# A mixture-of-experts layer: experts in groups of four with 32 slots each, weights through a ring of five 4 MB buffers

**Profiler page.** One profiled execution on the slowest core, in us unless ns is written; L12 is line 12 of the kernel. 1 busy time (PEld: TensorE's weight loads), 2 busy tenths in 40 slices (PEclk: granted clock), 3 DMA queues, 4 the chain that ended last, 5 costly groups with the idle time before them and its releaser, 6 DMA issues.

```text
span 2084.1 us, 29978 instructions
## 1 busy us (share of the span) xinstructions
PE 2029.4 (97%) x12969; PEld 1501.9 (72%) x12969; DVE 676.2 (32%) x916; ACT 615.6 (30%) x725; POOL 9.4 (0%) x41
## 2 busy tenths in 40 slices
PE   7999999999999999999799999999999999999997
PEld 7999999999999999999745555355554455553552
DVE  4433566446555545544301011111011110111112
ACT  5333543345564333434311111111111111111112
POOL 1000000000000000000000000000000000000000
PEclk9999999999999999999899999999999999999999
DMA  7556555454445666568779999999999999999973
GB/s 235 182 182 192 171 162 162 143 182 122 122 139 175 191 188 194 183 206 283 282 299 383 387 385 429 385 387 386 387 418 395 382 392 386 386 426 386 390 305 156
DMA packets 202618, 580.79 MB, mean 279 GB/s; under 512 B 14420, under 2 KB 174632, under 8 KB 177208
## 3 DMA queue, kind: packets, MB, share of 16 engines
q1 hardware_dynamic: 202552, 579.82, 73.6%
HBM read 577.70 MB, written 2.10 MB: 278 GB/s over the span
## 4 chain that ended last, share of the span: by engine, by line
PE 94%; DVE 2%; DMA 1%; ACT 1%; SPq 1%; issue 0%; DVEq 0%; ACTq 0%
PE ps L986 21%; PE ps L635 13%; PE ps L636 13%; PE ps L637 13%; PE ps L959 11%; PE ps L1004 11%; PE ps L970 5%; PE ps L994 1%; PE ps L769 1%; DMA at<-in_w_in_dram 1%; PE ps L745 1%; PE ps L701 0%; DVE wlo L1368 0%; PE ps L715 0%; PE ps L987 0%
## 5 line engine op out<-in xcount | busy, mean ns | idle before, releaser
L1368 DVE TENSOR_TENSOR wlo<-at,whi 128x2048 fp32r<-128x2048 f32 x156 | 357.0, 2291 | 313.4 <-ACT whi L1090 313.3
L986 PE MATMUL ps<-at,at 128*64 128x512 f32 x1024 | 445.1, 592 | 2.6 <-DVE at L1667 1.4
L987 PE MATMUL ps<-at,at 128*64 128x512 f32 x1024 | 445.2, 592 | 0.0
L635 PE MATMUL ps<-hThi,whi 128*128 128x256 f32 x1408 | 394.2, 280 | 1.1 <-DVE wlo L1368 1.1
L636 PE MATMUL ps<-hTlo,whi 128*128 128x256 f32 x1408 | 392.4, 279 | 0.0
L637 PE MATMUL ps<-hThi,wlo 128*128 128x256 f32 x1408 | 392.4, 279 | 0.0
L1090 ACT ACTIVATE whi<-at 128x2048 fp32r<-128x2048 f32 x156 | 298.0, 1914 | 257.6 <-PE ps L637 211.0
L986 PEld LDWEIGHTS ps<-at,at 128*64 128x64 f32 x1024 | 140.0, 137 | 293.5 <-issue 293.5
L637 PEld LDWEIGHTS ps<-hThi,wlo 128*128 128x128 f32 x1408 | 267.0, 190 | 0.0
L635 PEld LDWEIGHTS ps<-hThi,whi 128*128 128x128 f32 x1408 | 264.6, 188 | 1.7 <-DVE wlo L1368 1.3
L636 PEld LDWEIGHTS ps<-hTlo,whi 128*128 128x128 f32 x1408 | 264.6, 188 | 0.0
(11 more groups left out here) (277 smaller groups left out, 2340.4 us busy)
## 6 DMA issues: line engine op xcount, KB each, us to landing
at<-in_expert_w_down_dram SPq DMA_DIRECT2D x64, 2048.0 KB, 11.1
at<-in_expert_w_up_dram SPq DMA_DIRECT2D x64, 2048.0 KB, 17.1
at<-in_expert_w_gate_dram SPq DMA_DIRECT2D x64, 2048.0 KB, 12.6
at<-in_w_in_dram SPq DMA_DIRECT2D x116, 1024.0 KB, 5.3
at<-in_w_out_dram SPq DMA_DIRECT2D x16, 1024.0 KB, 7.4
at<-in_w_br_moba_dram SPq DMA_DIRECT2D x8, 1024.0 KB, 5.8
at<-in_w_br_gla_dram SPq DMA_DIRECT2D x8, 1024.0 KB, 5.8
at<-in_w_br_nsa_dram SPq DMA_DIRECT2D x8, 1024.0 KB, 5.8
```

What stands on the lines that cost most here:

```text
L635: mm(o, ah, bh, start=start, stop=False)
L986: mm(ps[0:SLOTS, 0, :], xk, unit_g[u][:, j], start=k == 0, stop=k == KT - 1)
L987: a = mm(ps[SLOTS:P, 0, :], xk, unit_u[u][:, j], start=k == 0, stop=k == KT - 1)
L1368: v.tensor_tensor(wlo[:, slot], raw[:, rslot], whi[:, slot].bitcast(F32), ALU.subtract).then_inc(s_lo, 1)
```

**Timings so far.**

- median of 3 runs: 2080.24 us (2079.39 to 2083.51)
- profiled execution, span: 2084.1 us
- PE busy: 2029.4 us (97%)
- DVE busy, ACT busy: 676.2 us, 615.6 us
- DMA, whole span: 580.79 MB, mean 279 GB/s

**Reference program.**

```python
def hier_moe(h, rg_w, rg_b, re_w, re_b, w_gate, w_up, w_down):
    ...
    grp = jnp.argmax(g_logits, axis=-1)              # one of 4 groups
    ...
    top_v, top_i = lax.top_k(e_in, MOE_TOPK)         # 2 of its 8 experts
    w = jax.nn.softmax(top_v, axis=-1) * p_grp[:, None]
    ...
    def expert_block(args):
        toks, e = args
        xb = ht[toks]                                # w_gate, w_up: 2048 x 512, w_down: 512 x 2048
        return (jax.nn.silu(xb @ w_gate[e]) * (xb @ w_up[e])) @ w_down[e]
    ...
    y_rows = y_rows * row_w[:, None].astype(y_rows.dtype)
    y = jax.ops.segment_sum(y_rows, row_tok, num_segments=T)
```

**Modification.** Experts run in eight groups of four, with 32 slots each. A matmul of one expert writes 32 of the 128 output partitions, and four matmuls, one for each expert, stand side by side. Gate goes to one PSUM bank and up to another, so silu and the product come before the turn. The weights are cut in bays: a bay is a quarter of the rows of gate, up or down for four experts, 4 MB, loaded by four transfers of 1 MB (8 KB in each partition). Five buffers of 4 MB are used in a ring, each loaded again when TensorE has used the bay in it (`s_bay`). Gather and scatter use PSUM banks 6 and 7 in turn. An expert with over 32 tokens makes the loop run again.

```diff
-SLOTS = 64
-NPAIR = NE // 2
+SLOTS = 32
+QUAD = 4
+NQ = NE // QUAD
+GU_BAYS, DN_BAYS = 8, FT
+BAYS = GU_BAYS + DN_BAYS
+NBAY = NQ * BAYS
+NSLOT = 5
...
+            def load_bay_part(b, e):
+                n, i = divmod(b, BAYS)
+                slot = b % NSLOT
+                ex = QUAD * n + e
+                if i < GU_BAYS:
+                    src = (gate_v, up_v)[i % 2][ex, :, 4 * (i // 2):4 * (i // 2) + 4].rearrange("p j f -> p (j f)")
+                else:
+                    src = down_v[ex, :, i - GU_BAYS]
+                sp.dma_start(bay[slot][:, e], src).then_inc(s_land[slot], 16)
...
+            for b in range(NSLOT, NBAY):
+                sp.wait_ge(s_bay, b - NSLOT + 1)
+                for e in range(QUAD):
+                    load_bay_part(b, e)
...
+            def gate_up(q, n):
+                pe.wait_ge(s_xgA, q * (2 * NQ) + (2 * n + 2))
+                pe.wait_ge(s_xgD, q * (2 * NQ) + (2 * n + 2))
+                for i in range(GU_BAYS):
+                    w = landed(q, BAYS * n + i)
+                    for j in range(4):
+                        k = 4 * (i // 2) + j
+                        for e in range(QUAD):
+                            last = mm(ps[SLOTS * e:SLOTS * e + SLOTS, i % 2, :], xgT[:, k, SLOTS * e:SLOTS * e + SLOTS],
+                                      w[:, e, j * FF:j * FF + FF], start=k == 0, stop=k == KT - 1)
+                    last.then_inc(s_bay, 1)
...
+            def down(q, n):
+                pe.wait_ge(s_hm, q * NQ + (n + 1))
+                for j in range(DN_BAYS):
+                    w = landed(q, BAYS * n + GU_BAYS + j)
+                    for c in range(4):
+                        for e in range(QUAD):
+                            last = mm(ps[SLOTS * e:SLOTS * e + SLOTS, 2 + c, :], hmid[:, j, SLOTS * e:SLOTS * e + SLOTS],
+                                      w[:, e, c * W:c * W + W], start=j == 0, stop=j == FT - 1)
+                        if j == FT - 1 and c < 3:
+                            last.then_inc(s_dn, 1)
+                    last.then_inc(s_bay, 1)
...
+                gather(q, 0)
+                for n in range(NQ):
+                    gate_up(q, n)
+                    if n < NQ - 1:
+                        gather(q, n + 1)
+                    turn_mid(q, n)
+                    down(q, n)
+                    scatter(q, n)
```

More of the change, by code:

```diff
@@ L53 @@
 FT = FF // P
-SLOTS = 64
-NPAIR = NE // 2
+SLOTS = 32
[5 more added lines that the diff above has]
+NSLOT = 5
+SLOT_USES = [(NBAY - i + NSLOT - 1) // NSLOT for i in range(NSLOT)]
 W = 512
@@ L295, in build @@
         xgT = sm(0, 2048).rearrange("p (k s) -> p k s", k=KT)
-        osb = sm(2048, 2048)
-        gusb = sm(4096, 512)
-        hmid = sm(4608, 256).rearrange("p (j s) -> p j s", j=FT)
+        osb = [sm(2048 + W * i, W) for i in range(2)]
+        hs = sm(3072, W)
+        hmid = sm(3584, W).rearrange("p (j s) -> p j s", j=FT)
         Sb = sm(4864, 256).rearrange("p (a s) -> p a s", a=TT)
@@ L302, in build @@
         iota = sm(5632, SLOTS)
+        thr, over = sm(5664, 8), sm(5672, 8)
         posm = sm(5696, 64).rearrange("p (a e) -> p a e", a=TT)
@@ L322, in build @@
         M = sm(5380, 64).rearrange("p (a n) -> p a n", a=TT)
[L324 to L330, removed]
+        UN = QUAD * USIZE
+        REGION = (4, 2, 1, 0, 3)
+        bay = [ar(r * UN, UN).rearrange("p (e n) -> p e n", e=QUAD) for r in REGION]
+        gfb = sm(0, D)
+        ssfp = sm(3072, TT * 4).rearrange("p (a c) -> p a c", a=TT)
         s_x = [sem(f"s_x{t}") for t in range(TT)]
@@ L360, in build @@
         s_re, s_rex, s_M, s_pos, s_route = sem("s_re"), sem("s_rex"), sem("s_M"), sem("s_pos"), sem("s_route")
[L361 to L366, removed]
+        s_land = [sem(f"s_land{i}") for i in range(NSLOT)]
+        s_bay, s_xg, s_xgA, s_xgD = (sem(n) for n in ("s_bay", "s_xg", "s_xgA", "s_xgD"))
+        s_G, s_Sm, s_tr, s_hm, s_silu, s_mid, s_ST, s_STc = (
+            sem(n) for n in ("s_G", "s_Sm", "s_tr", "s_hm", "s_silu", "s_mid", "s_ST", "s_STc"))
         s_dn, s_osb, s_sc, s_add = sem("s_dn"), sem("s_osb"), sem("s_sc"), sem("s_add")
@@ L473, in _ @@
                 if i in (8, 11):
-                    load_down_half(0, 0, wd, (i - 8) // 3)
+                    for e in (0, 1) if i == 8 else (2, 3):
+                        load_bay_part(0, e)
+                if i == 13:
+                    load_bay_part(1, 2)
+                    load_bay_part(1, 3)
                 if i == 4:
@@ L479, in _ @@
                     sp.dma_start(rbb[:, GROUPS:36], re_b[0].partition_broadcast(P)).then_inc(s_rw, 16)
[L481 to L491, removed]
@@ L495, in _ @@
-            load_up(2, 0, 0)
             sp.wait_ge(s_lo, U_END)
-            load_up(1, 1, 1)
-            sp.wait_ge(s_use, U_END - 1)
-            load_gate(0, 1, 0)
+            load_bay_part(2, 2)
+            load_bay_part(2, 3)
+            load_bay_part(1, 0)
             sp.wait_ge(s_use, U_END)
-            load_gu(3, 0, 1)
+            load_bay_part(2, 0)
+            load_bay_part(2, 1)
             sp.wait_ge(s_hg, N_CG)
-            load_gate(2, 0, 0)
-            load_up(0, 1, 0)
@@ L505, in _ @@
-            load_gate(1, 1, 1)
+            load_bay_part(1, 1)
+            for b in (3, 4):
+                for e in range(QUAD):
[3 more added lines that the diff above has]
+                for e in range(QUAD):
+                    load_bay_part(b, e)
             sp.wait_ge(s_route, 1)
             npass = sp.value_load(npass_i[0:1, 0:1], min_val=1, max_val=T // SLOTS)
[L510 to L530, removed]
             with sp.If(npass > 1):
                 with sp.Fori(1, npass) as q:
[L534 to L548, removed]
@@ L551, in _ @@
-            sp.wait_ge(s_gu, npass * NE)
+                    for b in range(NBAY):
+                        sp.wait_ge(s_bay, q * NBAY + max(b - NSLOT + 1, 0))
+                        for e in range(QUAD):
+                            load_bay_part(b, e)
+            sp.wait_ge(s_tr, npass * NQ)
             sp.dma_start(gfb, final_g.partition_broadcast(P)).then_inc(s_gf, 16)
@@ L940, in _ @@
             logits(N_CG - 1)
-            pe.wait_ge(s_rc, 4)
+            pe.wait_ge(s_rc, 5)
             pe.wait_ge(s_M, 1)
@@ L951, in _ @@
             npass = pe.value_load(npass_i[0:1, 0:1], min_val=1, max_val=T // SLOTS)
-            def gather(m, half):
-                for k in range(8 * half, 8 * half + 8):
-                    o = ps[:, 2 + k // 4, (k % 4) * P:(k % 4 + 1) * P]
-                    for t in range(TT):
[L959 to L1020, removed]
-                turn_gate_up(n)
-                if not first:
-                    scatter(m - 1, 1)
-                if last_of_pass:
-                    gate_up(n + 1, 1, uses, m, halves=(0,))
-                down(n, m, 0, wd)
-                gate_up(n + 1, 1, uses, m, halves=(1,) if last_of_pass else (0, 1))
-                if not last_of_pass:
-                    pe.wait_ge(s_G, m + 2)
-                    pe.wait_ge(s_add, m * 8 + 8)
-                    gather(m + 1, 0)
-                turn_gate_up(n + 1)
-                if not last_of_pass:
-                    gather(m + 1, 1)
-                pe.wait_ge(s_Sm, m + 1)
-                for t in range(TT):
-                    a = nc.tensor.transpose(ps[:, 0, t * P:t * P + P], Sb[:, t], ident)
-                a.then_inc(s_ST, 1)
-                pe.wait_ge(s_osb, n + 1)
-                down(n + 1, m, 1, wd_last if last_of_pass else wd)
@@ L1043, in _, with gather @@
-            with pe.Fori(0, npass) as q:
-                base = q * NPAIR
-                pe.wait_ge(s_G, base + 1)
-                pe.wait_ge(s_add, q * (8 * NPAIR) + 8)
-                pair(base, q * NPAIR, True, False)
-                with pe.Fori(1, NPAIR - 1) as i:
-                    pair(base + i, q * NPAIR + i, False, False)
-                pair(base + (NPAIR - 1), q * NPAIR + (NPAIR - 1), False, True)
-                for t in range(TT):
-                    scatter(base + (NPAIR - 1), t)
+            def gather(q, n):
+                pe.wait_ge(s_G, q * NQ + (n + 1))
+                if n >= 2:
+                    pe.wait_ge(s_add, q * (8 * NQ) + 8 * n)
+                for rd in range(4):
+                    if rd == 2:
+                        pe.wait_ge(s_xgA, q * (2 * NQ) + (2 * n + 1))
+                    if rd == 3:
+                        pe.wait_ge(s_xgD, q * (2 * NQ) + (2 * n + 1))
+                    for i in range(4):
+                        k = 4 * rd + i
+                        o = ps[:, 6 + rd % 2, i * P:i * P + P]
+                        for t in range(TT):
+                            last = mm(o, h2[:, t, :].rearrange("p (c k) -> p k c", k=KT)[:, k], Gb[:, t],
+                                      start=t == 0, stop=t == TT - 1)
+                    last.then_inc(s_xg, 1)
@@ new lines, in landed @@
+            def landed(q, b):
+                slot = b % NSLOT
```

(194 more changed lines are left out.)

2 lines of the change are left out of this document (added).

**Predicted.** With TensorE's work halved, the weight stream was taken to bound the expert stage: from 1060 us, 381.7 MB at 422 GB/s end at 1964, and the tail gives a profile of 1994, timed 1988 us, range 1968 to 2015.

**Outcome.** The edit saved 4.1% of the run time.

| | before | after |
|---|---|---|
| median of 4 runs | 2080.89 us (2079.39 to 2083.51) | 1996.28 us (1994.74 to 1999.92) |
| ratio | | 0.9593, 95% interval 0.9579 to 0.9606 |
| profiled execution, span | 2084.1 us | 1993.5 us |
| PE busy | 2029.4 us (97%) | 1647.1 us (83%) |

A forecast was written before the change was run, and what follows sets the result against it.

The forecast's parts named there:

- TensorE set the stage before, and the stream had a tenth to spare: Expert stage before: TensorE busy in all 52 us of the windows, DMA share 0.92 with 386 GB/s.
- Four side by side cost four experts what a pair cost, 65 us: Expert stage matmuls: a pair costs 65 us, sixteen pairs 1046; four experts cost the same 65, 523 in all.
- Then the stream sets the end: Expert stage after: 50.3 MB for four experts at 429 GB/s take 117 us, so TensorE leaves the path.
- Even if only two ran together it would be 107 us: Expert stage, fallback: with only two of four matmuls running together, TensorE takes 107 us against 117 of stream.
- Pauses for gather and transposes are shorter than what the buffers hold: Expert stage: pauses of about 20 us are shorter than the four buffers under way, 39 us.
- The rate: 422 GB/s, a little under 429, for the transfers of 1 MB: Weight stream: 429 GB/s lowered to 422 because each transfer is 1 MB instead of 2 MB.
- The first buffer is free at 1060, the bytes end at 1964, 29.5 us follow: Expert stage: 21 MB loaded by 1060, 381.7 MB take 904 us; then 15, 10.5 and perhaps 4 us of tail.
- The profile would read 1994; timed runs are 4 us under it: 1988: Whole kernel: the profile reads 1994 us and timed runs, 4 us under it, 1988.
- In the tail the lowered clock may add 4 us: Tail of the expert stage: TensorE waits between buffers, and its lowered clock may add 4 us.
- Slower if any expert has over 32 tokens: Expert stage: a second pass reads all 402.7 MB again, about 950 us, giving 2940; slower had chance 0.08.

**Why the prediction held: TensorE fell under the weight stream.**

The main cause: the change halves TensorE's work for each expert, from 63.9 us for two experts to 64.6 us for four, and the stage is then set by the weight stream, which needs 119.6 us for four experts at 421 GB/s (402.7 MB in all, of which the first 21 MB are loaded before the stage begins). The kernel went from 2080.89 to 1996.28 us (ratio 0.9593, 0.9579 to 0.9606); forecast were 1988 us and a range of 1968 to 2015. The mechanism was right; in the sum, three errors cancelled and two others make up the 8 us that are left.

- **TensorE set the stage before, and the stream had a tenth to spare.** Held. With half of the weight bytes left out, the kernel before took 2081.34 us, a ratio of 0.9998 (0.9979 to 1.0017), with PE busy in all 832 us of the window.
- **Four side by side cost four experts what a pair cost, 65 us.** Held. With only a quarter of the bytes loaded, the changed kernel took 1569.08 us, and a group of four came every 64.6 us: 27.67 gate and up, 14.24 gather, 13.94 down, 7.70 scatter. That run shows what the halved work would be worth with the stream out of the way, some 510 us; the change gains 85 of them. TensorEngine Tiling (Array Packing) in the Trainium skill, section Theoretical Speedup, gives a tiling factor of four, and up to four times the speed, for a dimension of 32 or less. Here 256 instructions in 27.67 us are eight instructions for four experts in 0.865 us, and before, two steps of 0.434 us were four instructions for two experts, so this trace agrees as far as it goes: with four side by side instead of two, twice the experts in the same time.
- **Then the stream sets the end.** Held, from both sides. With the matmuls reordered so that TensorE was busy 653 instead of 563 us in 832, the time stayed at 1997.72 us. With transfers of 2 MB, the rate rose from 421 to 428 GB/s and the time fell to 1981.61 us, which is what 381.7 MB save at that rate. And with every matmul of the stage done twice, TensorE needed 126.0 us for four experts, more than the stream, and the kernel took 2064.92 us in one run, 17 under the kernel before. TensorE's work there was 1.8 us less in each group than the 127.8 before, 14 us over eight groups, so what else is new, the order of the loads among it, explains little of the 85 us.
- **Even if only two ran together it would be 107 us.** Not tested as meant. With the matmuls in pairs a bay (4 MB of weights, 32 matmuls) took 5.38 us at the full clock, not 6.94, since the pairs overlap in part, so this order cost less than 107 us. The conclusion it stood for was shown by the other runs.
- **Pauses for gather and transposes are shorter than what the buffers hold.** Held: over the 832 us the stream stood at a share of 1.01, with gathers of 14.24 us in between.
- **The rate: 422 GB/s, a little under 429, for the transfers of 1 MB.** Held: 421 in the windows, and 428 with 2 MB. Smaller transfers did run slower, as assumed; that the loss would be 7 GB/s was a guess that came out.
- **The first buffer is free at 1060, the bytes end at 1964, 29.5 us follow.** The sum held by luck. The stream came back at about 1056, 4 us early (between 1054 and 1064 its share was 0.79). The last bytes landed at 1968.15, so the stretch took 912 us instead of 904, though 381.7 MB at 421 GB/s are 907. The tail was 25.3 us, 4 less than said. These errors cancel to under 1 us. The early start belongs to the single execution: the first gather, said to start at 1041.7, started anywhere between 1032.5 and 1041.7 in the eight profiled executions, at 1035.67 in the kernel before with half of the bytes and at 1036.21 in the changed one. In the other 5 us of the stretch a load of 1 MB for the last norm shared the queue (issued at 1949.4, landed 21.2 us later), and from 1964 on the rate was down to about 250 GB/s; how the 5 us divide between these was not followed up.
- **The profile would read 1994; timed runs are 4 us under it: 1988.** The first half was met (1993.5), the second is where the 8 us come from. First, 1994 less 4 is 1990, so 2 us are a slip. Second, the 4 us came from one profiled execution of the kernel before (2084.1) less the median of other executions. Where span and time are of the same execution, the time is 1.7 us longer (1995.22 for the span of 1993.5), and the median lies at 1996.28, so the offset was wrong by nearly 7 us.
- **In the tail the lowered clock may add 4 us.** The clock did fall, to 0.83 in the mean of the stage: TensorE works 3.64 to 6.4 us on a bay and then waits for the next one. In the tail the last 32 matmuls took 5.34 instead of 3.64 us, so 1.7 us are lost. Anywhere else the slower matmuls end before the next bay lands, 9.94 us after the one before, and cost nothing.
- **Slower if any expert has over 32 tokens.** Did not occur: the stage read the weights once. With other inputs it may.

**What to carry to other kernels.**

When two limits stand close together, halving one is worth only the distance to the other. Work out the time of each for the new kernel, TensorE's from its matmuls and the stream's from bytes over the sustained rate, and forecast from the longer. Afterwards the cheapest gain lies on the new limit: here transfers of twice the size gave 15 us, and 90 us more of busy TensorE changed nothing that could be measured. (In the run with the larger transfers some rows were swapped between experts, so it shows what the stream gains, and not a finished kernel.) To find which of two busy engines binds, leave out half of one's work: before the change the DMA share of 0.94 looked near its limit, and half of the bytes were worth nothing.

**What the runs showed of the hardware.**

- The stream was held at 421 GB/s over 832 us with 8 KB in each partition and 1 MB a transfer, and at 428 with 16 KB and 2 MB, both at a DMA share of 1.01. DMA: Bandwidth & Descriptors in the Trainium skill, section Where 436 GB/s comes from, gives 435 GB/s as the ceiling of the ports into SBUF, and these rates lie 3% and 2% under it. The same section says that between HBM and SBUF the HBM side binds, at about 358 GB/s for a core; with one core at work this case measured more, and the measurement decides.
- An order of two column tiles, then the other two, is not twice as slow as four side by side. 128 matmuls took 15.90 us against 13.94; only 32 that stood alone took 5.38 against 3.64.
- TensorE paced by bays of 9.94 us ran at a mean clock of 0.83 of 2.4 GHz (so a third of the time at 1.2 GHz), and the same burst of 32 matmuls took anything from 3.64 us to 6.4 us. With bursts of 5.38 us and more, from the reordered matmuls, the mean was 0.89, and the time was the same.
